# Index key pages loaded by indirect DMAs, and the thresholds of the two widest prompt tiles found by ScalarE and GpSimd beside VectorE

## The edit

1. The index key pages are loaded by GpSimd's indirect DMAs: two for each unit, each of 128 rows of 8 keys (2 KB), by block numbers that one small TensorE product and one VectorE operation make from the page table. Four units fit the ring (now in the region of kT) instead of two. The first four units are issued before GpSimd's first stores of the projection, the others between the steps of its bisection. The turns, dots and the evacuation of the page scores take the new order of the keys.
2. VectorE bisects tiles 2 to 5 only (384 to 768 wide). For tiles 6 and 7 (896 and 1024 wide) ScalarE sums the signs of threshold minus score, and GpSimd moves the thresholds by integer arithmetic: 32 steps, two to each unit of ScalarE's loop over the pages. VectorE settles its four tiles, waits for the wide thresholds, makes them exact with a few small operations and one more count, and settles the two wide tiles.
3. Some semaphores are merged, and the constants for the block numbers are added.

```diff
@@ -126,7 +128,7 @@
         u = view("iqT", TILES * W).rearrange("p (t n) -> p t n", t=TILES)
         vn = view("ikc", TILES * W).rearrange("p (t n) -> p t n", t=TILES)
         xring = view("ikc", 3 * D).rearrange("p (s n) -> p s n", s=3)
-        ikc = view("ikc", 2048).rearrange("p (s j e d) -> p s j e d", s=2, e=2, d=HD)
+        ikc = view("kT", 4096).rearrange("p (s e j d) -> p s e j d", s=4, e=2, d=HD)
         ikcT = view("ikc", 2048, 2048).rearrange("p (s n) -> p s n", s=2)
         zr = view("z", 3 * W).rearrange("p (s n) -> p s n", s=3)
         rb = view("rbuf", 2048).rearrange("p (s n) -> p s n", s=2)
...
@@ -157,6 +159,9 @@
         m8 = stats[:, 64:72]
         thr_bits, step_down = stats[:, 300:306].bitcast(I32), stats[:, 308:314].bitcast(I32)
         thr, counts, kept = stats[:, 300:306], stats[:, 316:322], stats[:, 324:330]
+        size, floor_, above, gap = (stats[:, 332 + 4 * i:334 + 4 * i] for i in range(4))
+        thr2, counts2, step2 = stats[:, 352:354], stats[:, 356:358], stats[:, 360:362].bitcast(I32)
+        thr2_bits, over2, side2 = stats[:, 352:354].bitcast(I32), stats[:, 364:366].bitcast(I32), stats[:, 368:370].bitcast(I32)
         sign_out = view("rbuf", SEQ, SEQ).bitcast(BF16)
         bsd = stats[0:SROWS, 80:88]
         vss = stats[:, 96:168].rearrange("p (t h) -> p t h", t=TILES)
...
@@ -496,7 +500,10 @@
 
         @block.sync
         def _(sp):
-            sp.dma_start(ptab[:, :], io["page_table"].rearrange("(a b) n -> a (b n)", a=1)).then_inc(s_pt, 16)
+            sp.dma_start(pages_in[0:8, :].rearrange("a (b q) -> a b q", b=SB),
+                         io["page_table"].rearrange("b (q a) -> a b q", a=8), allow_slow_non_contiguous=True).then_inc(s_pt, 16)
+            sp.dma_start(spread[0:8, :], io["c_spread"]).then_inc(s_pt, 16)
+            sp.dma_start(within, io["c_within"]).then_inc(s_pt, 16)
 
             def load_x(t):
                 if t >= 3:
...
@@ -539,29 +546,9 @@
             for t in range(3, TILES):
                 load_x(t)
             load_w(2)
-            sp.wait_ge(s_pt, 16)
-            sp.wait_ge(s_xTp, TILES)
-
-            def load_index_pages(it, half, first=False):
-
-                for slot in range(2):
-                    for e in range(2):
-                        for j, page in enumerate(page_numbers(sp, it * (2 * NPAGES) + ((slot - 8 * half) * NPAGES + e * 16 + half * 8), 8)):
-                            if not first and (e, j) == (0, 0):
-                                sp.wait_ge(s_ct, it * 2 + (slot - 1))
-                            sp.dma_start(ikc[:, slot, j, e, :],
-                                         io["cache_idx_k"][0, bass.ds(page, 1), :, :].rearrange("a p d -> (a p) d")).then_inc(s_ikc[slot], 16)
-
-            load_index_pages(0, 0, True)
             load_w(3)
             sp.wait_ge(s_front, BY_DISTANCE)
             sp.dma_start(toep_dram, toep_row[0:H, :].unsqueeze(1).to_broadcast([H, P, NEAR])).then_inc(s_tod, 16)
-            with sp.Fori(1, 4) as it:
-                load_index_pages(it, 0)
-            with sp.Fori(4, 6) as it:
-                load_index_pages(it, 1)
-            with sp.Fori(6, 8) as it:
-                load_index_pages(it, 1)
 
             sp.wait_ge(s_scm, NT - 1)
             sp.dma_start(scd[SROWS:P, HALF:SCORES], scn[0:SROWS, :]).then_inc(s_scn, 16)
...
@@ -729,10 +716,48 @@
             link(nc.gpsimd.memset(wd, 0.0))
             nc.gpsimd.memset(scd[0:SROWS, HALF:SCORES], NEG).then_inc(s_built, 1)
             link(nc.gpsimd.memset(qbd, 0.0))
+            def load_index_pages(un):
+
+                half, b = divmod(un, SB)
+                if un >= 4:
+                    pool.wait_ge(s_ct, un - 3)
+                for e in range(2):
+                    col = 4 * b + 2 * e + half
+                    pool.indirect_dma_start(out=ikc[:, un % 4, e].rearrange("p j d -> p (j d)"), out_offset=None,
+                                            in_=io["cache_idx_k"][0].rearrange("n (g j) d -> (n g) (j d)", j=8),
+                                            in_offset=bass.IndirectOffsetOnAxis(ap=block_of[:, col:col + 1], axis=0)).then_inc(s_ikc[un % 4], 16)
+
             for t in range(TILES):
                 pool.wait_ge(s_ssq, t + 1)
                 root(ssq, rstd, t)
-
+            pool.wait_ge(s_front, BLOCKS)
+            for un in range(4):
+                load_index_pages(un)
+
+
+            def move_wide_thresholds():
+
+                pool.wait_ge(s_scm, NT - 2)
+                nc.gpsimd.memset(thr2_bits, 0).then_inc(s_thr2, 1)
+                for k in range(32):
+                    if k >= 2 and k % 2 == 0 and k // 2 + 3 < 2 * SB:
+                        load_index_pages(k // 2 + 3)
+                    half_step = float(2 ** (30 - k)) if k < 31 else 0.0
+                    pool.wait_ge(s_cnt, k + 1)
+                    pool.wait_ge(s_thr2, k + 1)
+                    for j in range(2):
+                        nc.gpsimd.tensor_scalar(over2[:, j:j + 1], counts2[:, j:j + 1], float((NT - 1 + j) * P - 2 * TOPK + 1),
+                                                -2.0 * half_step if 0 < k < 31 else (1.0, -1.0)[k > 0], ALU.is_gt, ALU.mult).then_inc(s_pool, 1)
+                    step[0] += 2
+                    pool.wait_ge(s_pool, step[0])
+                    if k == 0:
+                        link(nc.gpsimd.tensor_tensor(thr2_bits, thr2_bits, over2, ALU.subtract))
+                        link(nc.gpsimd.tensor_scalar(side2, over2, -2.0, 1.0, ALU.mult, ALU.add))
+                        link(nc.gpsimd.tensor_scalar(step2, side2, half_step, None, ALU.mult))
+                    else:
+                        link(nc.gpsimd.tensor_scalar(over2, over2, half_step, None, ALU.add))
+                        link(nc.gpsimd.tensor_tensor(step2, over2, side2, ALU.mult))
+                    nc.gpsimd.tensor_tensor(thr2_bits, thr2_bits, step2, ALU.add).then_inc(s_thr2, 1)
 
             for c, t in zstores:
                 name, r = CHUNKS[c][0], rows_of(t)
...
@@ -748,6 +773,8 @@
                 else:
                     dst = io[out[1]][0].rearrange("b t d -> (b t) d" if name == "small" else "b t h d -> (b t) (h d)")
                 pool.dma_start(dst, z).then_inc(s_zs[n_of(c, t) % 3], 16)
+                if (c, t) == (0, NT):
+                    move_wide_thresholds()
                 if (c, t) == (3, 0):
 
                     pool.wait_ge(s_tev, tjob_at[(2, NT)] + 1)
...
@@ -942,6 +969,16 @@
                     act.wait_ge(s_cd, 2 * (un - 1))
                 nc.scalar.activation(ikcT[:, un % 2, :], ps[:, 0:2, :].rearrange("p a n -> p (a n)"), ACT.Copy).then_inc(s_cT, 1)
 
+            def count_by_sign(first, last):
+
+                for k in range(first, last):
+                    act.wait_ge(s_thr2, k + 1)
+                    for i, at_ in ((NT - 2, 0), (NT - 1, SEQ)):
+                        n = (i + 1) * P
+                        ins = nc.scalar.activation(sign_out[:, at_:at_ + n], view("score", n, sc_off[i]), ACT.Sign, scale=-1.0,
+                                                   bias=thr2[:, i - NT + 2:i - NT + 3], accum_out=counts2[:, i - NT + 2:i - NT + 3])
+                    ins.then_inc(s_cnt, 1)
+
             evacuate_index_pages(0)
             for un in range(2 * SB):
                 if un + 1 < 2 * SB:
...
@@ -951,10 +988,15 @@
                     if un:
                         act.wait_ge(s_ch, 2 * (un - 1) + r2 + 1)
                     nc.scalar.activation(rb4[:, r2, :], ps[:, 2 + r2, :], ACT.Relu).then_inc(s_cr, 1)
+                    if r2:
+                        count_by_sign(2 * un, 2 * un + (1 if between[un] or un % SB == SB - 1 else 2))
                 if un % SB == SB - 1:
                     half = un // SB
                     act.wait_ge(s_ch, 2 * un + 2)
-                    nc.scalar.activation(scd[:, half * D:(half + 1) * D], ps[:, 4:6, :].rearrange("p a n -> p (a n)"), ACT.Copy).then_inc(s_cs, 1)
+                    nc.scalar.activation(scd[:, half * D:(half + 1) * D].rearrange("p (g i j) -> p j i g", i=4, j=2),
+                                         ps[:, 4:6, :].rearrange("p j (i g) -> p j i g", i=4), ACT.Copy).then_inc(s_cs, 1)
+                if between[un] or un % SB == SB - 1:
+                    count_by_sign(2 * un + 1, 2 * un + 2)
                 run_items(between[un], evacuate, evacuate_t)
             act.wait_ge(s_wsp, 1)
             nc.scalar.activation(wsT.rearrange("p h t -> p (h t)"), ps[:, 0:2, :].rearrange("p a n -> p (a n)"), ACT.Copy).then_inc(s_wse, 1)
...
@@ -1115,6 +1157,8 @@
 
             dve.wait_ge(s_cps, 1)
             nc.vector.tensor_copy(cols, ps[:, 4, 0:112]).then_inc(s_col, 1)
+            dve.wait_ge(s_pt, 48)
+            nc.vector.tensor_copy(pages_f[0:8, :], pages_in[0:8, :]).then_inc(s_front, 1)
             dve.wait_ge(s_col, 1)
 
             def scale(t):
...
@@ -1133,6 +1177,8 @@
                 if t:
                     gain(t - 1)
             gain(TILES - 1)
```

(132 more changed lines are left out.)

3 lines of the change are left out of this document (removed).

## What the kernel has to compute

```python
def indexer_scores(iq, iw, ik):
    dots = jnp.einsum('bthd,bsd->bths', iq.astype(jnp.float32), ik.astype(jnp.float32)) * (IDX_DIM ** -0.5)
    return jnp.einsum('bths,bth->bts', jax.nn.relu(dots), iw.astype(jnp.float32) * (IDX_HEADS ** -0.5))

def select_keys(scores, q_pos, n_keys, k_sel):
    adm = jnp.arange(n_keys)[None, None, :] <= q_pos[None, :, None]
    _, idx = lax.top_k(jnp.where(adm, scores, NEG), k_sel)
    return idx
...
def sparse_attn_prompt(q, k, v, iq, iw, ik, rel_bias):
    b, s = q.shape[0], q.shape[1]
    k_sel = min(TOPK_MAX, s // 4)
    ...
        idx = select_keys(indexer_scores(iqb, iwb, ik), q_pos, s, k_sel)
        kg = k[bidx, idx]
        vg = v[bidx, idx]
        return sparse_attend(qb, kg, vg, idx, q_pos, rel_bias)
...
def sparse_attn_sample(q, k_new, v_new, iq, iw, ik_new, cache_k, cache_v, cache_idx_k, layer, page_table, rel_bias):
    ...
    ik_past = cache_idx_k[layer, page_table].reshape(db, past, IDX_DIM)
    ik_all = jnp.concatenate([ik_past, ik_new.astype(ik_past.dtype)], axis=1)
    q_pos = past + jnp.arange(t)
    idx = select_keys(indexer_scores(iq, iw, ik_all), q_pos, n_keys, k_sel)
    ...
    phys = page_table[bidx, pidx // page_size]
    kg = jnp.where(in_past, cache_k[layer, phys, row].astype(k_new.dtype), k_new[bidx, nidx])
    vg = jnp.where(in_past, cache_v[layer, phys, row].astype(v_new.dtype), v_new[bidx, nidx])
    return sparse_attend(q, kg, vg, idx, q_pos, rel_bias).reshape(db, t, B_WIDTH)
```

## The kernel as it stood

| what | value |
|---|---|
| time, median of 3 | 2100.02 us (2097.59 to 2101.33) |
| the profiled execution | 2099.68 us, span 2097.9 us |
| busy share of the span | PE 88%, DVE 54%, ACT 29%, POOL 21% |
| chain that ended last, by engine | PE 54%, DVE 24%, POOL 5%, issue 5%, DMA 4%, ACT 3% |
| of it the bisection's counts, L1183 | 8.1% |
| TensorE, DVE, ACT, POOL busy in 212:300 us (88 us) | 60.64, 85.60, 17.25, 0.00; granted clock 0.83 |
| the same in 300:402 us (102 us) | 67.27, 99.62, 19.78, 0.00; granted clock 0.80 |
| the same in 402:500 us (98 us) | 98.00, 91.36, 18.46, 6.22; granted clock 1.00 |
| TensorE's matmul wait for index pages, L1548, 212:402 us | 62.1 us |
| SyncE's index page loads, L552 | x256, 32 KB each |
| GpSimd's indirect DMAs of key and value rows, L801 | mean 1276 and 969 ns of GpSimd |
| GpSimd's tensor_scalar on one column, L714 | mean 218 ns |

### Its profile

One profiled execution on the slowest core, in us unless ns is written; L12 is line 12 of the kernel. 1 busy time (PEld: TensorE's weight loads), 2 busy tenths in 40 slices (PEclk: granted clock), 3 DMA queues, 4 the chain that ended last, 5 costly groups with the idle time before them and its releaser, 6 DMA issues.

```text
span 2097.9 us, 23549 instructions
## 1 busy us (share of the span) xinstructions
PE 1840.6 (88%) x7856; PEld 1260.1 (60%) x7856; DVE 1132.7 (54%) x1791; ACT 606.6 (29%) x1044; POOL 436.6 (21%) x554
## 2 busy tenths in 40 slices
PE   5998666899999469999698859999999999899997
PEld 4644223344444245555333339999999999787775
DVE  3035999999999858888400143333333333344444
ACT  2135121211100215656211142322233222333332
POOL 2000000000008446666477500000000000000000
PEclk6799788899999759999799979999999999999999
DMA  3203111112100067776787511111111110643433
GB/s 135 65 1 69 38 39 37 40 68 73 68 0 0 25 192 209 217 221 206 259 251 223 171 38 51 42 48 40 40 50 40 50 40 20 212 140 110 158 115 110
DMA packets 150548, 205.12 MB, mean 98 GB/s; under 512 B 49075, under 2 KB 101660, under 8 KB 150336
## 3 DMA queue, kind: packets, MB, share of 16 engines
q1 hardware_dynamic: 127216, 131.10, 20.4%
q0 software_dynamic: 22240, 72.12, 11.5%
q10 hardware_dynamic: 1024, 1.05, 0.2%
HBM read 187.26 MB, written 16.80 MB: 97 GB/s over the span
## 4 chain that ended last, share of the span: by engine, by line
PE 54%; DVE 24%; POOL 5%; issue 5%; DVEq 4%; DMA 4%; ACT 3%; SPq 0%; ACTq 0%; POOLq 0%
PE ps L1754 25%; PE ps L1785 13%; DVE arena L1183 8%; POOL arena L801 5%; PE ps L1488 5%; DVE arena L1221 4%; DVE arena L1219 4%; DVEq L1226 3%; PE ps L1651 3%; DMA bias_by_distance<-arena 2%; PE ps L1701 1%; PE ps L1631 1%; DVE arena L1311 1%; PE ps L1523 1%; PE ps L1668 1%
## 5 line engine op out<-in xcount | busy, mean ns | idle before, releaser
L1754 PE MATMUL ps<-hT_part,ffn_weight_parts 128*128 128x364 f32 (+1 forms) x3168 | 529.9, 330 | 4.7 <-DVE ffn_weight_parts L1401 4.7
L1754 PEld LDWEIGHTS ps<-hT_part,ffn_weight_parts 128*128 128x128 f32 x3168 | 529.7, 189 | 4.9 <-issue 4.9
L1488 PE MATMUL ps<-arena 128*128 128x512 f32 (+3 forms) x1008 | 410.7, 571 | 3.2 <-DVE arena L1150 3.2
L1488 PEld LDWEIGHTS ps<-arena 128*128 128x128 f32 (+1 forms) x1008 | 188.7, 205 | 210.6 <-issue 206.3
L1785 PE MATMUL ps<-w_down_parts,gated_parts 128*128 128x512 f32 (+1 forms) x1188 | 276.2, 396 | 15.0 <-DVE arena L1454 9.1
L1785 PEld LDWEIGHTS ps<-w_down_parts,gated_parts 128*128 128x128 f32 (+1 forms) x1188 | 219.9, 185 | 71.0 <-issue 16.0
L801 POOL DMA_INDIRECT arena<-in_cache_k,arena x128 | 163.3, 1276 | 119.7 <-DVE arena L1315 60.1
L1183 DVE TENSOR_SCALAR_CACHE_REDUCE arena<-arena 128x384 bf16<-128x384 f32 (+2 forms) x192 | 168.9, 943 | 1.1
L1440 DVE TENSOR_TENSOR w_down_parts<-arena,w_down_parts 128x1024 fp32r<-128x1024 f32 x66 | 80.9, 1226 | 159.8 <-ACT gated_parts L1093 159.8
L1415 DVE TENSOR_SCALAR arena<-arena 128x1024 f32 (+3 forms) x44 | 22.8, 562 | 233.8 <-ACT arena L1068 233.8
L801 POOL DMA_INDIRECT arena<-in_cache_v,arena x128 | 124.0, 969 | 66.5 <-issue 39.5
(11 more groups left out here) (246 smaller groups left out, 2128.8 us busy)
## 6 DMA issues: line engine op xcount, KB each, us to landing
arena<-in_w_down SPq DMA_DIRECT2D x66, 512.0 KB, 3.6
arena<-sampled_queries SPq DMA_DIRECT2D x64, 256.0 KB, 4.1
arena<-in_w_in SPq DMA_DIRECT2D x6, 2048.0 KB, 8.1
arena<-in_w_gate SPq DMA_DIRECT2D x22, 512.0 KB, 3.8
arena<-in_w_up SPq DMA_DIRECT2D x22, 512.0 KB, 3.8
arena<-in_cache_idx_k SPq DMA_DIRECT2D x256, 32.0 KB, 1.7
arena<-in_x_prompt SPq DMA_DIRECT2D x8, 512.0 KB, 4.5
arena<-in_w_o SPq DMA_DIRECT2D x2, 2048.0 KB, 19.2
```

Of the source, the lines that this page charges most:

```text
L1488: ins = nc.tensor.matmul(ps[0:r, bank_of(n), 0:width], xT[:, k, t * P:t * P + r], w[:, k, :], start=(k == 0), stop=(k == KD - 1))
L1754: ins = nc.tensor.matmul(ps[:, 3 * w + g, 0:e - a], w_parts[w][:, i, k * P:(k + 1) * P], hT[j][k][:, a:e], start=(k + n == 0), stop=(k + n ...
```

## On the chip

The kernel now needs 1.7% less time.

| | before | after |
|---|---|---|
| median of 4 runs, us | 2098.81 (2096.10 to 2101.33) | 2064.77 (2062.56 to 2068.02) |
| ratio to before, 95% interval | | 0.9833 [0.9818, 0.9847] |
| span of the profiled execution, us | 2097.9 | 2060.8 |
| ScalarE's last page evacuation (16th unit) starts | 407.1 | 367.0 |
| wide thresholds ready, as VectorE goes on with them | | 384.65 |

The account below looks back on a forecast made before the run. VectorE's bisection sets the end of the 212 to 434 us stage, with TensorE and the index pages a nearly equal rival. Lists 38 us earlier, front 4 us: 2100 - 38 + 4 = 2066 us, range 2042 to 2092.

Parts of the forecast that it names:

- VectorE's step: VectorE's bisection: without the two wide counts (2.3 us) a step falls from 5.93 to about 3.65 us.
- The pace of the wide thresholds: ScalarE's unit loop: about 8 us without a projection, 13.5 with; eight pairs of 21 us from 212 end near 378.
- The strongest rival: GpSimd's steps beside VectorE take twice as long, over 6 us a step, thresholds after 425, 2115 us; chance of slower 0.09.
- After the thresholds: Between wide thresholds and sampled lists: one more count and settling of the wide tiles (13.6 us), 17 us in all.
- The front: Ahead of the bisection: eight GpSimd gather issues, the small page table load and two more links cost perhaps 4 us.
- TensorE behind the lists: TensorE's projections move up by 20 to 25 us, had 25 us of slack behind the lists, so they follow.
- Behind the lists: The part of the kernel after the sampled lists: nothing changes.

Follow-up runs that it names:

- the short signs: The kernel after, with signs taken over only 128 columns of each wide tile, against a constant that fits 128 columns: 2025.65 us, one run.

## Looking back

### Why the prediction was right, and where its terms were off

The prediction said: VectorE's bisection sets the start of the sampled lists; without the two widest tiles its steps fall from 5.93 to 3.65 us; the wide thresholds then become ready near 378 us, at the pace of ScalarE's loop over the 16 units of index pages; the lists start 38 us earlier, the front loses 4, the rest stays, and the kernel takes 2066 us. It took 2064.8.

**The main cause.** The sampled lists, 32 rounds on VectorE that everything behind waits for, start at 401.8 us instead of 433.9. They start earlier because VectorE counts 2304 columns in a step instead of 4224, and because ScalarE and GpSimd deliver the other two thresholds at 384.65, soon enough. They can do that only because the page units no longer wait for SyncE's 256 small DMAs: the sixteenth unit is evacuated at 367.0 instead of 407.1. Both halves are needed. With the pages alone the kernel took 2100.0 us against 2099.6 before (ratio 0.9996, 0.9986 to 1.0006), since VectorE's six-tile bisection still set the start of the lists (436.6). With the thresholds alone, pages still by SyncE, it took 2105.6 us (ratio 1.0026, 1.0013 to 1.0040), since the steps came at SyncE's pace, 13.3 us for two, and VectorE waited 76 us for the last threshold. Together they gave 34 us.

**VectorE's step: right.** Forecast 3.65 us, measured 3.67 (32 steps from 215.2 to 332.7). Its four tiles are settled at 350.75, forecast 347; most of the difference is the later start of the stage.

**The pace of the wide thresholds: right within 7 us.** The forecast was about 8 us for a unit without a projection and 13.5 for one with; measured, 7.9 and 13.3 (page evacuations at 301.42, 309.28 and 322.53). The thresholds were ready at 384.65 instead of 378. Of the 6.7 us some 2.7 are the later start (the bias store that VectorE waits for lands at 215.1 instead of 212.4), and 2 are the forecast's own sum: eight pairs of 21 us from 212 end at 380, not 378, and 8 and 13.5 make 21.5, not 21. With nothing in between, one step of ScalarE and GpSimd takes 3.7 us (sign pairs at 224.21 and 227.89), so 32 would need 118 us and be done near 334; in the loop they take 168. What stretches them is the work between them in ScalarE's program order: it cannot take the next sign before the projection is evacuated. The Trainium skill, in "PSUM — Partial Sum Buffer", section "Engine vs sequencer instructions", says that the queues of ScalarE, VectorE and GpSimd are strictly first in, first out; by that rule, the trace agrees (ScalarE idles 4.13 us for a projection until 321.22, and GpSimd had written the next threshold by 318.55). Two experiments show the loop. With the eight projections moved behind the units the thresholds were ready at 339.2. With signs over 128 columns only, they were ready at 350.9, and a pair of units took 16.9 us.

**The strongest rival did not come.** It had GpSimd's steps twice as long, over 6 us for a step of both engines, and 2115 us. Where nothing else lies between two sign pairs ScalarE waits 1.4 us for GpSimd, and the forecast had 1.5.

**After the thresholds: right.** Forecast 17 us, measured 17.2 (384.65 to 401.81).

**The front: smaller than forecast.** For the part ahead of VectorE's bisection the forecast was a loss of 4 us. VectorE's stage begins at 212.4 in the profile before and at 215.1 in that of after, 2.7 later. But this start varies from run to run: it lay at 213.8 in the kernel with the thresholds alone, which has the old front, and at 214.9, 212.4 and 215.1 in the three other experiments, which have the new one. So the change costs somewhere between nothing and 2.7 us in front.

**TensorE behind the lists: the conclusion right, both sizes wrong.** The prediction let TensorE's projections move up by 20 to 25 us, with 25 us of slack behind the lists, so that they follow. They moved up by 35.6 us (ScalarE's last evacuation of them starts at 647.9 instead of 683.5). And the slack was less: the 25 us are one wait of TensorE for VectorE, but the chain that counts runs from the last projection through GpSimd's gating (its norm and products of the chunk MLP), TensorE's products on it and ScalarE's last evacuations to the load of the bias, which must go out ahead of the store of the distances. In after that load goes out at 682.9 and the store at 698.95, so the slack was 16 us at most. By the forecast's own shifts the projections would have lagged 13 to 18 us behind the lists, about all of that slack; that they did not is luck in this term. With the projections moved behind the units the load went out 12.7 us later, the lists started 37 us earlier, and the kernel was still 8.7 us slower (2073.4). With the short signs, where the lists started 34 us earlier and the projections ended 38 us earlier, one execution took 2025.7. So moving the lists further forward pays only while TensorE's projections move with them.

**Behind the lists: forecast nothing, measured 4.6 us.** The first and the last max lie 250.8 us apart before, 246.2 after. The max, find and replace operations are the same to 0.3 us. 3.2 us are the idle time before each max (15.9 us in all before, 12.7 after). It goes with the threshold half (12.6 with the thresholds alone, 15.9 with the pages alone); what in the program causes it was not found. 1.3 us are the casts beside GpSimd's gating work, 211 ns before, 169 after.

**The sum is in part luck.** In the profiled executions the lists start 32.1 us earlier where 34 were forecast, and they give 4.6 us and the tail 0.4 where nothing was: 37.1 us of span against 34. The medians differ by 34.0, since the profiled execution of after is 2.2 us below its median and that of before 0.9 above. So 2066 stands nearer to 2064.8 than its terms stand to theirs.

### What to carry to other kernels

When a wait of one engine and a chain of another end near each other, removing either alone may give nothing, or lose. Here the page loads alone gained nothing, the thresholds alone lost 6 us, and both together gained 34, because the help for VectorE ran in a loop that SyncE's page transfers paced. Before a latency chain is threaded into another engine's loop, count the chain's steps from the last iteration backwards, with all that program order puts between them; the steps behind the last visible event are what is forgotten (with the thresholds alone, four steps behind the last page evacuation took 17 us). And read the slack of a side chain from its own last link to the common point, not from the first wait on the other engine.

### What was not expected of the hardware

- TensorE after a wait: four 512-column products took 1.98 us after 1.18 us of idleness and 3.50 us after 3.84 us. The first was in the kernel with the signs over 128 columns, the second in after. The granted clock was 1.00 in the first stretch and 0.56 in the second; between 212 and 300 us its mean was 0.87 in after, 0.98 with the short signs, 0.99 with the pages alone. So 2.7 us of extra waiting for ScalarE went with another 1.5 us of TensorE. The levels are those of "TensorE: Matmul & The Clock Gate" in the Trainium skill (Part 1), 1.2 and 2.4 GHz; the granted clock of 0.56 in the one stretch and 1.00 in the other agrees with nearly all of the one at the lower level and the other at the higher. The wait just before does not decide alone: with the projections moved, four such products took 3.78 us after a wait of 0.70 us and 2.45 us after one of 3.83.
- VectorE's casts beside GpSimd: in the lists of the kernel with the pages alone, where GpSimd was busy for 73.8 us of the stage, the mean cast took 232 ns, against 169 in after with 62.2 us. How busy GpSimd is does not explain it alone: before, with 63.5 us, it was 211. From the first to the last max the pages alone took 256.1 us instead of 246.2. Only 2 us of that are casts; 3.2 are the idle time before each max and 4.1 that before the replace operations. The group's rows (busy us, mean ns), first of the pages alone, then of after:

```profile
L1234 DVE CAST arena<-arena 128x8 uint32 x31 | 7.2, 232 | 0.0
```

```profile
L1284 DVE CAST arena<-arena 128x8 uint32 x31 | 5.2, 169 | 0.0
```

  "SBUF — State Buffer" in the Trainium skill, section "Who interferes with whom", says that a copy or cast of VectorE in a two-port mode and a GpSimd instruction shut each other out for a whole instruction. The longer casts agree with it; no run here shows in which mode these small casts run, or isolates the port.
- GpSimd's integer steps ran as fast beside VectorE's counts as alone, but slower beside its settling. Beside the counts, with VectorE 93% busy (81.64 of 88 us), the last operation of a step took 0.19 to 0.21 us and the two compares at its start 0.40 to 0.55; the same with VectorE idle, after 350.75. Beside the settling of VectorE's four tiles (332.7 to 350.75) the two compares took up to 1.40 us:

```profile
339.06 1.26 POOL L749 TENSOR_SCALAR arena<-arena 128x1 int32<-128x1 f32 x2 [2.39 <-ACT arena L978]
...
349.42 1.40 POOL L749 TENSOR_SCALAR arena<-arena 128x1 int32<-128x1 f32 x2 [5.30 <-ACT arena L978]
...
354.07 0.40 POOL L749 TENSOR_SCALAR arena<-arena 128x1 int32<-128x1 f32 x2 [2.38 <-ACT arena L978]
```

  The pair of units there, from the projection at 335.60 to the next at 358.64, took 23.0 us, the five pairs before it 21.4 to 22.3. How much of this is GpSimd's was not followed. Such pairs were slow beside the settling in two other kernels too, up to 1.52 us with the thresholds alone and 1.87 with the short signs; in none of the four kernels with GpSimd's steps did a pair outside the settling take over 0.6. Not every pair beside it is slow: with the projections moved none took over 0.6. No run here isolates the cause.
- An indirect DMA of 128 rows of 2 KB took 0.97 us of GpSimd at the median (0.94 to 1.21); two replaced sixteen of SyncE, whose unit took 13.3 us.
